# Two transformer blocks on one core: the opening's low parts shared with GpSimd, other fetch order, small values by channel

### Which function is being tuned?

```python
cs = silu(c)
mod = cs @ w_ada + b_ada                       # 6 x 1024 modulation values
h = rmsnorm(x, norm1_g) * (1 + scale1) + shift1
proj = h @ w_in                                # qa 512, ka 128, va 128, qd 512, kd 512, vd 512, ga, gd 1024 each
out_a = sliding_window_attention(qa, ka, va)   # 8 heads, 2 key/value heads
out_d = differential_attention(qd, kd, vd)
...
mem_n = rmsnorm(mem, g_mem)                    # second block; its keys and values need no x
k_m, v_m = split(mem_n @ w_mem_kv, 2)
```

### What was edited?

GpSimd subtracts the second half (1024 columns) of the low parts of units 4, 5 and 6; VectorE makes their first half only, and unit 7 is halved too. TensorE waits for the second halves only from channel tile 4 on. The fetch order of the start changes, and modulation pieces 8 and 9 are folded after units 8 and 12, not at the end of the opening. Some folds are called by halves, with low parts between them. The small values `va` are computed by channel (weights stationary, 256 positions moving) like the small keys, copied to `va_c`, and turned by two transposes in the slot of unit 8 into `vtok`, where they had been computed by position. A few semaphores are shared (`first_hi` and `first_lo` become the first counts of `half_hi` and `half_lo`).

```diff
-    w = MEMKV + 4 + FIRST
+    w = WIN1 + FIRST + 1
...
+    after[WIN1 + 8] = (9,)
...
-START_PLAN = [("w", 0), ("w", 1), ("w", 2), ("ada", 0), ("ada", 1), ("w", 3), ("ada", 2), ("w", 4), ("ada", 3), ("w", 5),
-              ("w", 6), ("ada", 4), ("w", 7), ("ada", 5), ("ada", 6), ("ada", 7), ("ada", 8), ("ada", 9)]
-HALVED = (MEMKV + 1, MEMKV + 2, MEMKV + 3, WIN1 + FIRST, WIN1 + FIRST + 1)
+START_PLAN = [("w", 0), ("w", 1), ("w", 2), ("ada", 0), ("w", 3), ("ada", 1), ("ada", 2), ("w", 4), ("w", 5), ("ada", 3),
+              ("w", 6), ("ada", 4), ("w", 7), ("ada", 5), ("ada", 6), ("ada", 7), ("w", 8), ("ada", 8)]
+POOLED = (WIN1, WIN1 + 1, WIN1 + 2)
+HALVED = (MEMKV + 1, MEMKV + 2, MEMKV + 3, *POOLED, WIN1 + 3, WIN1 + FIRST, WIN1 + FIRST + 1)
+HALF_LO = tuple(w for w in HALVED if w not in POOLED)
...
                     sp.wait_ge(raw_done, it * BODY + (RAW_OF[RING[q - RAW]] + 1))
+                    if RING[q - RAW] in [("w", w) for w in POOLED]:
+                        sp.wait_ge(sem("pool_low"), POOLED.index(RING[q - RAW][1]) + 1)
...
+            for w in POOLED:
+                pool.wait_ge(hi_ready, w + 1)
+                pool.wait_ge(gemm_done, w - SPLIT + 1)
+                c = slice(UNIT // 2, UNIT)
+                nc.gpsimd.tensor_tensor(wlo[:, w % SPLIT, c], raw[:, ring_slot(("w", w)), c], f32(whi[:, w % SPLIT, c]),
+                                        ALU.subtract).then_inc(sem("pool_low"), 1)
...
+            round_unit(MEMKV + 3)
             memory_keys(0)
             memory_keys(1)
-            round_unit(MEMKV + 3)
             act.wait_ge(sem("vec_landed"), 16)
             first_tile(0)
-            first_tile(1)
             act.wait_ge(emptied["act"], EVACUATED[MEMKV + 1][1])
             copy(memk_sq[:, :, :], kmem[:, :, :], ACT.Square).then_inc(sem("memk_sq"), 2)
+            first_tile(1)
+            memory_values(0)
             round_unit(WIN1)
             first_tile(2)
-            memory_values(0)
             round_unit(WIN1 + 1)
             memory_values(1)
+            act.wait_ge(sem("memk_mean"), 1)
+            copy(memk_saved, ps[:, NORMS["memk"][2], 0:8]).then_inc(sem("memk_saved"), 1)
             first_tile(3)
             round_unit(WIN1 + 2)
...
-            round_unit(WIN1 + 3)
+            arrived(WIN1 + 3)
+            round_half(WIN1 + 3, 0)
             first_tile(4)
+            round_half(WIN1 + 3, 1)
...
+                if s == 5:
+                    act.wait_ge(sem("turned_in"), 2)
+                    copy(vtok[:, :, 512:640], pair(ps[:, PV_BANK, 0:S])).then_inc(sem("kava_ready"), 1)
...
-                        empty(w, vtok[:, :, 512:640], pair(bank[:, S:2 * S]))
+                        empty(w, va_c[:, :], bank[:, S:2 * S])
...
-            def fold_ada(a):
+            def fold_ada(a, part=None):
...
                 for half, c in enumerate(columns):
+                    if part not in (None, half):
+                        continue
...
-                                        ALU.subtract).then_inc(sem("half_lo"), 1)
-                    if half == 0:
+                                        ALU.subtract).then_inc(raw_done if w in POOLED else sem("half_lo"), 1)
+                    if half == 0 or w in POOLED:
                         return
...
             first_gain(0)
+            split_low(MEMKV + 3, fold=False)
             first_gain(1)
-            split_low(MEMKV + 3, fold=False)
             first_low(0)
+            first_gain(2, 0)
             first_low(1)
-            first_gain(2)
+            first_gain(2, 1)
             split_low(WIN1, fold=False)
             first_low(2)
+            split_low(WIN1 + 1, fold=False)
             first_gain(3)
-            split_low(WIN1 + 1, fold=False)
             first_low(3)
             split_low(WIN1 + 2, fold=False)
             first_gain(4)
-            split_low(WIN1 + 3, fold=False)
+            split_low(WIN1 + 3, fold=False, half=0)
             first_low(4)
-            first_gain(5)
+            first_gain(5, 0)
+            split_low(WIN1 + 3, fold=False, half=1)
+            first_gain(5, 1)
             for i in (6, 7):
-                first_gain(i)
+                first_gain(i, 0)
                 first_low(i - 1)
+                first_gain(i, 1)
             first_low(7)
-            fold_ada(8)
-            fold_ada(9)
...
+                    if kt == KT // 2 and w in POOLED:
+                        pe.wait_ge(sem("pool_low"), POOLED.index(w) + 1)
+                    elif kt == KT // 2:
+                        pe.wait_ge(raw_done, RAW_OF[("w", w)] + 1)
                     pe.wait_ge(sem("hlo_ready"), kt + 1)
...
-                    for i in range(1 if IN1[w - WIN1] == "kava" else 2):
+                    for i in range(2):
                         ins = three(ps[:, b, S * i:S * i + S], wt(whi, w, kt, P * i, P, 256), wt(wlo, w, kt, P * i, P, 256),
                                     hhi[:, kt, :], hlo[:, kt, :], first and i == 0, last, skip_group_check=True)
-                    if IN1[w - WIN1] == "kava":
-                        for tt in range(NT):
-                            ins = three(ps[:, b, S + P * tt:S + P * tt + P], wt(whi, w, kt, P, P, 256),
-                                        wt(wlo, w, kt, P, P, 256), hhi[:, kt, P * tt:P * tt + P],
-                                        hlo[:, kt, P * tt:P * tt + P], False, last, weights_move=True,
-                                        skip_group_check=True)
...
+                if w == WIN1 + FIRST:
+                    pe.wait_ge(emptied["act"], EVACUATED[WIN1 + 2][1])
+                    for tt in range(NT):
+                        ins = nc.tensor.transpose(ps[:, PV_BANK, P * tt:P * tt + P], va_c[:, P * tt:P * tt + P], ident[:, :])
+                    ins.then_inc(sem("turned_in"), 1)
```

More of the change, by code:

```diff
@@ L244, in two_blocks @@
         g_two, _ = place("g_two", [P, 2, KT, S], F32R, at=y_at + 8 * S * 4)
+        va_c, _ = place("va_c", [P, S], F32, at=y_at + 4 * S * 4)
         spread_r, _ = place("spread_r", [P, S], F32)
@@ L362, in load_beside @@
                 elif i == 4:
-                    sp.wait_ge(sem("x_turned"), 1)
+                    sp.wait_ge(sem("turned_in"), 1)
                 sp.dma_start(side_slots[i], t["w_ada"][a].rearrange("p (a b) -> p a b", a=2)).then_inc(side_landed[i], 16)
@@ L471, in round_unit @@
                 slot = ring_slot(("w", w))
-                act.wait_ge(landed[slot], it * (16 * BODY // RAW) + 16 * ring_landings(("w", w)))
-                if w >= SPLIT:
-                    act.wait_ge(gemm_done, it * BODY + (w - SPLIT + 1))
+                arrived(w, it)
                 if w in HALVED:
@@ L479, in round_unit, with arrived @@
                 copy(whi[:, w % SPLIT, :], raw[:, slot, :]).then_inc(hi_ready, 1)
+            def arrived(w, it=0):
+                act.wait_ge(landed[ring_slot(("w", w))], it * (16 * BODY // RAW) + 16 * ring_landings(("w", w)))
+                if w >= SPLIT:
+                    act.wait_ge(gemm_done, it * BODY + (w - SPLIT + 1))
             def round_half(w, half):
@@ L557, in first_tile @@
                 if i == 0:
-                    act.wait_ge(sem("x_turned"), 1)
+                    act.wait_ge(sem("turned_in"), 1)
                 src = ps[:, TURN_BANK + i // 2, S * (i % 2):S * (i % 2) + S]
@@ L585, in _ @@
                 copy(whi[:, 0, 512 * q:512 * q + 512], raw[:, 0, 512 * q:512 * q + 512])\
-                    .then_inc(sem("first_hi") if q < 3 else hi_ready, 1)
+                    .then_inc(sem("half_hi") if q < 3 else hi_ready, 1)
             act.wait_ge(sem("c_spread"), 1)
@@ L600, in _ @@
                 copy(xn[:, tt, :], xt[:, tt, :], scale=rstd[:, c_one + tt:c_one + tt + 1]).then_inc(sem("xn_ready"), 1)
+            round_unit(MEMKV + 3)
             memory_keys(0)
             memory_keys(1)
-            round_unit(MEMKV + 3)
             act.wait_ge(sem("vec_landed"), 16)
             first_tile(0)
-            first_tile(1)
             act.wait_ge(emptied["act"], EVACUATED[MEMKV + 1][1])
             copy(memk_sq[:, :, :], kmem[:, :, :], ACT.Square).then_inc(sem("memk_sq"), 2)
+            first_tile(1)
+            memory_values(0)
             round_unit(WIN1)
             first_tile(2)
-            memory_values(0)
             round_unit(WIN1 + 1)
             memory_values(1)
+            act.wait_ge(sem("memk_mean"), 1)
+            copy(memk_saved, ps[:, NORMS["memk"][2], 0:8]).then_inc(sem("memk_saved"), 1)
             first_tile(3)
             round_unit(WIN1 + 2)
-            act.wait_ge(sem("memk_mean"), 1)
-            copy(memk_saved, ps[:, NORMS["memk"][2], 0:8]).then_inc(sem("memk_saved"), 1)
-            round_unit(WIN1 + 3)
+            arrived(WIN1 + 3)
+            round_half(WIN1 + 3, 0)
             first_tile(4)
+            round_half(WIN1 + 3, 1)
             act.wait_ge(sem("lam_dots"), 2)
@@ L677, in _ @@
             for s in range(18):
+                if s == 5:
```

(39 more changed lines are left out.)

### What did one profiled run look like?

One profiled execution on the slowest core, in us unless ns is written; L12 is line 12 of the kernel. 1 busy time (PEld: TensorE's weight loads), 2 busy tenths in 40 slices (PEclk: granted clock), 3 DMA queues, 4 the chain that ended last, 5 costly groups with the idle time before them and its releaser, 6 DMA issues.

```text
span 816.5 us, 14846 instructions
## 1 busy us (share of the span) xinstructions
PE 805.6 (99%) x6232; PEld 772.7 (95%) x6232; DVE 627.1 (77%) x916; ACT 438.5 (54%) x599; POOL 33.2 (4%) x32
## 2 busy tenths in 40 slices
PE   7899999999999999999999999999999999999998
PEld 7899899999999999999999999999999999999998
DVE  5998999887888986676977786644786876777765
ACT  7838567737555344444866546654436544545351
POOL 1100000000000000000000000000000121111210
PEclk9999999999999999999999999999999999999999
DMA  9997858974546875554453544444444654455501
GB/s 348 423 422 265 301 169 297 360 266 156 209 143 239 305 263 190 199 191 171 156 207 109 202 160 151 153 150 163 156 157 159 241 204 169 167 202 198 179 28 52
DMA packets 25489, 169.02 MB, mean 207 GB/s; under 512 B 2896, under 2 KB 3408, under 8 KB 5840
## 3 DMA queue, kind: packets, MB, share of 16 engines
q1 hardware_dynamic: 25280, 168.08, 57.1%
q10 hardware_dynamic: 144, 0.01, 0.0%
HBM read 167.03 MB, written 1.05 MB: 206 GB/s over the span
## 4 chain that ended last, share of the span: by engine, by line
PE 92%; DVE 3%; DMA 3%; ACT 1%; SPq 1%; issue 0%; ACTq 0%; DVEq 0%
PE ps L1633 63%; PE ps L1664 14%; PE ps L1666 7%; PE ps L1705 3%; DMA raw<-in_w_in 1%; PE ps L1885 1%; DMA raw<-in_w_mem_kv 1%; PE ps L1856 1%; PE ps L1857 1%; PE ps L1918 1%; ACT whi L462 1%; DVE side_x L957 1%; DVE xn L957 1%; DVE wlo L981 1%; PE ps L1865 0%; DVE side_y L957 0%
## 5 line engine op out<-in xcount | busy, mean ns | idle before, releaser
L981 DVE TENSOR_TENSOR wlo<-raw,whi 128x2048 fp32r<-128x2048 f32 (+1 forms) x130 | 291.5, 2247 | 89.5 <-ACT whi L462 85.3
L462 ACT ACTIVATE whi<-raw 128x2048 fp32r<-128x2048 f32 (+2 forms) x139 | 250.6, 1810 | 102.6 <-PE ps L1666 69.8
L1633 PE MATMUL ps<-h_two,whi 128*128 128x256 f32 x1328 | 243.7, 285 | 2.1 <-DVE wlo L981 2.1
L1633 PEld LDWEIGHTS ps<-h_two,whi 128*128 128x128 f32 x1328 | 206.9, 192 | 4.4 <-DVE wlo L981 2.3
L1633 PE MATMUL ps<-h_two,wlo 128*128 128x256 f32 x664 | 187.9, 283 | 0.0
L1633 PEld LDWEIGHTS ps<-h_two,wlo 128*128 128x128 f32 x664 | 127.3, 192 | 0.0
L1633 PE MATMUL ps<-flo,whi 128*128 128x256 f32 x352 | 99.7, 283 | 0.0
L1633 PE MATMUL ps<-fhi,wlo 128*128 128x256 f32 x352 | 99.6, 283 | 0.0
L1633 PE MATMUL ps<-fhi,whi 128*128 128x256 f32 x352 | 99.6, 283 | 0.0
L1664 PE MATMUL ps<-g_two,whi 128*128 128x512 f32 x256 | 90.8, 399 | 0.0
L1664 PE MATMUL ps<-h_two,whi 128*128 128x512 f32 x224 | 79.5, 399 | 0.0
(11 more groups left out here) (258 smaller groups left out, 1449.7 us busy)
## 6 DMA issues: line engine op xcount, KB each, us to landing
raw<-in_w_up SPq DMA_DIRECT2D x44, 1024.0 KB, 4.9
raw<-in_w_in SPq DMA_DIRECT2D x43, 1024.0 KB, 4.9
raw<-in_w_down SPq DMA_DIRECT2D x22, 1024.0 KB, 4.9
raw<-in_w_ada SPq DMA_DIRECT2D x14, 1024.0 KB, 5.2
raw<-in_branches SPq DMA_DIRECT2D x10, 1024.0 KB, 5.5
raw<-in_w_out SPq DMA_DIRECT2D x4, 1024.0 KB, 7.1
raw<-in_w_o SPq DMA_DIRECT2D x4, 1024.0 KB, 5.0
raw<-in_w_mem_kv SPq DMA_DIRECT2D x3, 1024.0 KB, 9.1
```

The lines of the kernel that those rows point to most:

```text
L462: return nc.scalar.activation(dst, src, func, **kw)
L981: V.tensor_tensor(wlo[:, w % SPLIT, c:UNIT], raw[:, slot, c:UNIT], f32(whi[:, w % SPLIT, c:UNIT]), ALU.subtract).then_inc(raw_done, 1)
L1633: ins = mm(out_, l, r, start=start and i == 0, stop=stop and i == 2, **kw)
```

### What were the times without the change?

| | us |
|---|---|
| median of 3 runs | 819.46 (818.67 to 820.07) |
| profiled execution, span of the core | 816.5 |
| TensorE matmul busy | 805.6 (99%) |
| VectorE busy | 627.1 (77%) |
| ScalarE busy | 438.5 (54%) |
| GpSimd busy | 33.2 (4%) |

### Did it help?

The kernel now needs 0.61% more time.

The changed kernel took 823.82 us (median of 5 runs, 823.39 to 825.15) against 819.46 us before: a recorded ratio of 1.0061, 95% interval 1.005 to 1.0072 (the quotient of the medians is 1.0053). It is slower by 4.4 us, where 3.7 us less were forecast; 823.82 lies above the stated range. The profiled span grew from 816.5 to 821.6 us.

What follows compares the result with a forecast made beforehand. TensorE was taken as fed by nearly full transfers and VectorE up to 60 us, and as full itself after the opening. Waits 3.7 + matmuls 1.2 - new wait 1.2 = 3.7 us off, giving 815.8 us, range 813.4 to 819.8.

Steps and rivals of the forecast that it cites:

- 3.7 us of waits: TensorE's waits in the opening after the first transfer, one of 2.1 and two of 0.8 us, all expected to go.
- the 2.1 us on a whole low part: TensorE's opening wait, to be removed by halving the first four units and fetching the second one earlier.
- the two waits of 0.8 us: TensorE's waits on halved low parts, to be removed by fetching the last memory unit earlier and a lighter VectorE.
- The matmul term: Small values by channel: three fewer matmuls in eight steps, at most 2.7 us; taken as 1.5 less 0.3 for turns.
- The relief of VectorE: VectorE sheds about 3.4 us for three halves of low parts, and two folds move into later stretches.
- GpSimd slows VectorE: Or GpSimd runs slower beside it: third half some 5 us late, TensorE waits, 821.0 us; chance of slower 0.12.
- GpSimd's length: About 5 us per half, from 2.5 us for 512 elements; three last 15 us, ending near 48 us.
- The new wait for the fourth tile of h: That tile's gain is fetched one transfer later, so it may hold TensorE for a new 1.2 us.
- The two late folds: Two folds move from the opening into later stretches, lightening VectorE; no cost there entered the sum.

Runs made afterwards that it cites:

- the first four experiments: GpSimd part alone (822.33 us), halves back to VectorE (820.83), that with early folds (821.94), changed kernel with GpSimd only writing (817.96); kernel before beside them 819.13.
- the last two: Changed kernel with halves back to VectorE and piece 3 first (819.55 us); kernel before with small values alone (818.41); kernel before beside them 819.14.

### Why was the prediction wrong?

The prediction had 3.7 us off; 4.4 us were added.

**Main cause: GpSimd's subtractions stop VectorE, for which the opening waits.** VectorE gave away three halves of 1.14 us and stood 2.1 us for each of them: its instructions took 2.53, 3.38 and 3.43 us beside GpSimd and 0.43 to 1.28 us without. Added alone to the kernel before, the hand-over made it 3.2 us slower (822.33 against 819.13 us). Taken back out of the changed kernel, it gave 3.0 us back (820.83 against 823.82 us; 2.7 us with each set against the kernel before timed beside it). With GpSimd only writing zeros in the same places, VectorE was not held up at all, and the kernel took 817.96 us. The Trainium skill says this on the page "SBUF — State Buffer", in the section "Who interferes with whom": a VectorE instruction with two SBUF inputs contends with a GpSimd instruction that reads SBUF, "not with one that only writes it". The traces agree, 2.1 us of standing beside each reading instruction and none beside a write of 0.96 us, down to a one-column instruction that took 2.17 us in place of 0.16.

**The step that failed: the sum was made on TensorE.** The prediction said that behind the opening TensorE is full, so that only its own waits and its own work count, and took off 3.7 us of waits and 1.2 us of matmuls. But VectorE was 96% busy from 30 to 60 us, and TensorE's waits were where VectorE's lateness showed. Before the change both engines came to the end of the opening together (VectorE's low part of unit 8 at 64.2 us, TensorE's last matmul ahead of it at 64.19), so time taken off TensorE alone wins nothing. A wait taken away at one place comes back at the next if VectorE is no earlier: the 2.1 us on a whole low part became 2.3 and 2.8 us on halved ones. Of the two waits of 0.8 us one did go, and the other fell to 0.5. The matmul term was too small as a size and too large as a gain: the small values by channel save TensorE 2.4 us in eight steps (not 1.5), but alone, in runs at full granted clock, they left the kernel where it was (818.42 against 818.53 us).

**The relief of VectorE was booked as free.** The prediction counted 3.4 us shed and saw GpSimd's cost only as a result that comes late; in the changed kernel VectorE stood 6.4 us for it. The prediction named "GpSimd slows VectorE" as the way to the other side, at 821.0 us and a chance of 0.12, but priced it as a late half for TensorE. In the runs no wait of TensorE on GpSimd appears; in the opening all are on VectorE.

**GpSimd's length was guessed too long, and its row held the warning.** The prediction doubled 2.5 us for 512 elements to 5 us for 1024; measured were 2.5 to 3.4 us, with GpSimd's own waiting. The row's mean held such waiting too. Of its eleven instructions in the kernel before, ten took 2.5 to 2.9 us; the one at 703 us began inside a subtraction of VectorE and ended 1.15 us behind it. The last one, with VectorE idle, took 1.29 us. GpSimd's timeline, then VectorE's, kernel before:

```profile
703.17 2.61 POOL L445 TENSOR_TENSOR fg<-fg,spread_r 128x512 f32<-128x512 f32 x1 [14.45 <-ACT fg L462]
...
802.02 1.29 POOL L445 TENSOR_TENSOR fg<-fg,spread_r 128x512 f32<-128x512 f32 x1 [10.91 <-ACT fg L462]
```

```profile
702.34 2.29 DVE L981 TENSOR_TENSOR wlo<-raw,whi 128x2048 fp32r<-128x2048 f32 x1
...
803.51 0.69 DVE L1440 TENSOR_TENSOR fp<-ps,g_low 128x512 f32<-128x512 f32 x1 [2.23 <-POOL fg L445]
```

**The new wait for the fourth tile of h was seen, and its size was right.** The modulation piece (3) for that tile is fetched one transfer later, and the prediction gave 1.2 us of TensorE's time for it. What it cost was VectorE's: with no low part between the fold of that piece and the tile's own low part, VectorE stood 1.09 us for ScalarE's tile and 0.52 us for ScalarE's high half of the next unit. With the three halves given back to VectorE, fetching and folding that piece first again took off 1.3 us (820.83 to 819.55 us).

**The two late folds were counted as gone.** Modulation pieces 8 and 9, now folded behind units 8 and 12, are 4.8 us of VectorE's work. Leaving the opening they shortened it by only 2.5 us (43.49 to 40.99 us, halves on VectorE in both), as TensorE then sets its end. Among the attention items, where VectorE is full too (9.93 us of 10 at 90 to 100 us), they cost 2.7 us. The two kernels' times, 821.94 and 820.83 us, do not part clearly, and in runs at the same mean granted clock they lie within 0.4 us of each other.

Together, from the profiles: the opening is 2.5 us longer, by 3.4 for GpSimd, 1.3 for the order and some 0.3 not traced, less 2.5 for the folds that left it; the attention items are 2.9 us longer with those folds in them; the profiled start was 0.3 us earlier. That is the 5.1 us between the two spans. What stays open is that 0.3 us, in which the halved units, the folds by halves and the small values by channel lie together, and why the profile with early folds began 1.0 us later.

### What carries over to other kernels?

Before work is moved off an engine that is full, ask what the other engine shares with it: in these runs a GpSimd instruction that read SBUF and a VectorE instruction with two SBUF operands ran one after the other. Such an offload pays only if GpSimd holds VectorE for less than the VectorE time that it saves (here 2.1 us against 1.14), or falls where VectorE waits anyway. Before a time from a row is scaled, look at single instructions behind its mean: two times for one form (here 2.61 and 1.29 us) may mean that the longer one holds a wait. Make the sum on the engine that is busy all through the stretch, not only on the one whose waits are listed, because a wait names the engine that is behind; where both arrive together, both have to be shortened. And when order is changed on a full engine, keep an independent instruction between a result sent to another engine and its return.

### What did the runs show of the hardware?

- A GpSimd `tensor_tensor` of 128x1024 holds up VectorE for about 2.1 us, whatever the size of the waiting instruction: those of 1, 256 and 1024 columns stood 2.0 to 2.2 us longer than elsewhere. It works the other way too: GpSimd's own records grew to 3.4 us where VectorE was first.
- TensorE's granted clock fell to half (1.2 GHz of 2.4) for 3.4 us in the changed kernel, after its wait of 2.3 us at 37 to 40 us with 1 matmul in two microseconds; in the stretch below it issued 10 matmuls in 2 us where a full one has 19 or 20. It cost nothing in the sum, since TensorE then waited 2.8 us for VectorE again at 49 us.

```profile
38.00:40.00 2.00, 0.24 (x1) 0.25 (x2) 2.00 (x2) 0.00 (x0) 0.62 (x1) 0.87 0.96 406
40.00:42.00 2.00, 2.00 (x10) 2.00 (x11) 2.00 (x3) 0.00 (x0) 0.00 (x0) 0.50 1.02 430
```

- A wait of about 2.1 us did not always lower it. The clock stayed full after 2.07 us in the kernel before and after 2.18 us with the halves on VectorE and early folds; it fell to half for 3.4 us after 2.17 us with late folds and after 2.09 us with the small values alone, and for 6.8 us after 4.1 us with the GpSimd part alone (the row below).

```profile
42.00:44.00 2.00, 1.75 (x8) 1.75 (x9) 0.62 (x3) 2.00 (x4) 0.01 (x1) 0.50 0.97 401
```

- What goes with it differs by kernel: the kernel before took 1.2 us more in runs with a mean granted clock of 0.998 than in those with 1.000 (819.61 against 818.44 us beside the first four experiments, 819.78 against 818.53 beside the last two), the kernel with the small values alone nothing (818.39 against 818.42).
- The same GpSimd form, 128x512, took 1.29 us with VectorE idle and 2.61 us when it began inside a VectorE subtraction.
- A matmul with 128 moving fp32r columns is hardly cheaper than one with 256: a step with 21 of 256 and 6 of 128 took 3.18 us, one with 24 of 256 took 2.88 us, so by 0.12 us for a wide one the narrow one cost 0.11 us.
